# Expert weights laid out by runs of eight rows: the hidden axis of a mixture-of-experts stage is dealt to the partitions in another order

## The chip, the cores and the metric

The kernel runs on one core of a Trainium2 chip, alone. The metric is the time of one execution on the device in microseconds; it was 608.22 us (median of 3 runs, 607.47 to 609.5). A core has five engines: PE (matmuls; its weight loads are shown as PEld), DVE (elementwise and reductions), ACT (activations and copies), POOL (copies and iota here) and SP (issues most of the DMA transfers here).

## What is computed

One decoder layer for 256 tokens of width 1024. A token mixer (three branches, not touched here) ends in a LayerNorm that gives h. Then the mixture of experts, which is what the change is about:

```python
scores = jax.nn.sigmoid((xb @ router_w).astype(jnp.float32))
_, sel = lax.top_k(scores + router_b, TOPK_EXPERTS)            # 4 of 32
...
a, u = jnp.split(jnp.einsum('td,edf->tef', xb, w_gu), 2, axis=-1)   # w_gu: 32 x 1024 x 512
h = jax.nn.silu(a) * u * gates[..., None]
routed = jnp.einsum('tef,efd->td', h, w_dn)                    # w_dn: 32 x 256 x 1024
a_s, u_s = jnp.split(xb @ ws_gu, 2, axis=-1)
return routed + (jax.nn.silu(a_s) * u_s) @ ws_dn
```

All data is float32. The expert weights are 64 MB (gate and up) and 32 MB (down), and every one is read once. The order in which the 1024 inputs are summed, or the 256 hidden values, is free, as long as both factors of a matmul have the same order.

## The kernel before

Each engine has its own program, written out by hand; semaphores order them. The order on an engine is the order of its code.

**The experts.** The 32 experts are worked through as 16 pairs p (`for p in range(NPAIR)` on every engine). Each expert has at most 64 slots for tokens, so a pair fills 128 partitions. For a pair PE runs `up(p)` (L1618, 32 matmuls: 8 blocks k of 128 inputs, two halves, for two experts; x is the stationary operand, the weights are the moving one), then ACT takes SiLU of the gate half (L744, `silu_e`), DVE multiplies it with the up half in PSUM and the gate value (L1220, `hid`), PE transposes `hid` (L1668), ACT copies that (`hidT`, L748), and PE runs `down(p)` (L1634). The result is split into a rounded high part and a low part (`y_high` on ACT L751, `y_low` on DVE L1233), and `add_out` (L1605) spreads both to the tokens with a one-hot matrix, one pair later. Between `up(p)` and the transposes PE has other work: in pairs 0 to 5 a `gather` of 16 matmuls (L1586, which collects the tokens for pairs to come) and in pairs 6 to 15 the first half of `add_out(p-1)`, 4 matmuls.

**The weights.** A load unit is 1 MB, 8 KB in each of 128 partitions. A pair has six: j = 0 to 3 are halves of the gate and up matrix of its two experts, j = 4 and 5 are the down matrices. There is room for 16 units in SBUF, used round robin. SP issues the units in order (`load_unit`, L407 to L413), each pair of units after the wait that says that its place is free (`s_gh` after a half of `up`, `s_dn` after `down`). The units 0 to 13 and 15 are loaded before the experts begin; unit 14 and the 80 from 16 on follow while they run. The views that the loads use are `gu_d` and `dn_d` (L343, L344):

```python
gu_d = w_expert_gu[0].rearrange("e (k p) n -> e p k n", p=P)
dn_d = w_expert_dn[0].rearrange("e (f p) n -> e p f n", p=P)
```

So partition p holds the inputs p, 128+p, 256+p and so on: a unit of the gate and up matrix is four rows of 2 KB in each partition, which lie 256 KB apart in memory; a unit of a down matrix is two rows of 4 KB.

**Ahead of the experts.** When h of a block b of 128 tokens is ready, ACT rounds it (`h_high`, L727) and DVE takes the rest (`h_low`, L1115, written over h itself). These are the parts that `gather` uses, with 128 columns of them as the stationary operand for each block k, and that `add_residual` (L1552) adds to the output banks through a rounded identity, 512 columns at a time. DVE also copies half of the transposed h (L1113), which PE needs for the router (L1559); DVE takes the router's parts from PSUM (L1118) and PE folds them (L1564). The choice of experts, the ranks of their tokens and the one-hot matrices follow on DVE; POOL reads 32 first places into registers (L533) and copies the tokens of each pair (`xw`, L541), for which `up(0)` waits. The shared expert runs beside it on PE (L1533, L1641), with `silu_s` (ACT L732) and `hid_s` (DVE L1186).

A path for an expert with more than 64 tokens (`over`) exists on every engine and is not entered with these inputs.

Of the kernel before, what the change touches and what calls it, by code (L numbers as in the profile page):

```python
# [24 lines left out]
F32 = mybir.dt.float32  # L25
# [7 lines left out]
P = 128  # L33
D = 1024
# [38 lines left out]
def build(nc, x, ln_in_g, ln_in_b, w_in, b_in, conv_dw, conv_b, conv_ln_g, conv_ln_b, w_conv_proj,  # L73
# [7 lines left out]
    with ctx:  # L81
# [105 lines left out]
        def exact_area(name, at, *shape):  # L187
            return exact(name, [P, *shape], pool_at + 4 * at)

        y_high = exact_area("y_high", 0, D)  # L190
        y_low = exact_area("y_low", D, D)
        silu_s = area(0, 2, SEQ)
        hid_s = area(2 * SEQ, 2, SEQ)
        ident_r = exact_area("ident_r", 2048, P)
        fold = area(2048 + P, NE)
        h_high = [exact_area("h_high0", 4256, D), exact_area("h_high1", 2208, D)]
        h_low = exact("h_low", [P, TB, D], h_at)
        window = [area(3232 + 2 * P * i, TB, P) for i in range(2)]
        one_hot = exact_area("one_hot", 3744, TB, SEQ)
        at = 5280  # L200
# [139 lines left out]
            u = 6 * p + j  # L340
            eng.wait_ge(s_un[u % NUNIT // 2], 32 * (u // NUNIT + 1))

        gu_d = w_expert_gu[0].rearrange("e (k p) n -> e p k n", p=P)  # L343
        dn_d = w_expert_dn[0].rearrange("e (f p) n -> e p f n", p=P)  # L344
        COUNT_MAX = SEQ

        def over(eng):
# [43 lines left out]
        @block.sync  # L391
        def _(sp):
            sp.dma_start(h[:, 0, :], x[0, 0:P, :]).then_inc(s_x[0], 16)
            for i, a in enumerate((ln_in_g, ln_in_b)):
                sp.dma_start(ln_rows[8 * i:8 * i + 8, :], a.rearrange("(m p) -> m p", p=P)).then_inc(s_lnr, 16)
            sp.dma_start(slot(0, KD, N_IDX_COLS)[:, :, NH_I:N_IDX_COLS], stream[0][0]).then_inc(s_w[0], 16)

            sp.dma_start(prow[0:32, :], b_in[0, 0:4096].rearrange("(m p) -> m p", p=P)).then_inc(s_par, 16)
            sp.dma_start(prow[32:56, :], b_in[0, COL_GATE:COL_GATE + 3072].rearrange("(m p) -> m p", p=P)).then_inc(s_par, 16)
            for r, a in ((56, conv_b), (60, conv_ln_g), (64, conv_ln_b), (68, hgrn_gamma), (72, hgrn_norm_g)):  # L400
                sp.dma_start(prow[r:r + 4, :], a[0].rearrange("(m p) -> m p", p=P)).then_inc(s_par, 16)

            sp.dma_start(prow[76:78, :], b_in[0, COL_IDX + 128:COL_IDX + 384].rearrange("(m p) -> m p", p=P)).then_inc(s_par, 16)
            for z in range(2):
                sp.dma_start(prow[78:79, 64 * z:64 * z + 64],
                             b_in[0, COL_IDX + 384:COL_IDX + 448].rearrange("(m p) -> m p", p=64)).then_inc(s_par, 16)
            def load_unit(p, j):  # L407
                dst, sem_in = unit(p, j), s_un[(6 * p + j) % NUNIT // 2]
                if j < 4:
                    sp.dma_start(dst.rearrange("p (k n) -> p k n", k=KD // 2),  # L410
                                 gu_d[2 * p + j % 2, :, KD // 2 * (j // 2):KD // 2 * (j // 2 + 1), :]).then_inc(sem_in, 16)
                else:
                    sp.dma_start(dst.rearrange("p (f n) -> p f n", f=2), dn_d[2 * p + j - 4]).then_inc(sem_in, 16)  # L413

            for n, (src, k, w) in enumerate(stream):
                if n == 0:
                    continue
                if n == 16:
                    sp.wait_ge(s_on, 1)
                    load_unit(0, 0)  # L420
                    load_unit(0, 1)
                if n == 18:
                    sp.wait_ge(s_ot, 1)
                    load_unit(0, 2)
                    load_unit(0, 3)
                if n >= WSLOTS:
                    sp.wait_ge(s_turn, free_at[n - WSLOTS])
                sp.dma_start(slot(n, k, w), src).then_inc(s_w[n % WSLOTS], 16)
            for u in (*range(4, 12), 15, 12, 13, 14, *range(16, 6 * NPAIR)):
                p, j = divmod(u, 6)  # L430
                if u < NUNIT:
                    if u == 15:
                        sp.wait_ge(s_turn, free_at[15])
                    elif u == 14:
                        sp.wait_ge(s_sdn, 1)
                    elif u % 2 == 0:
                        sp.wait_ge(s_turn, free_at[16 + (u - 4) // 2])
                else:
                    p_out, j_out = divmod(u - NUNIT, 6)
                    if j_out in (0, 2):  # L440
                        sp.wait_ge(s_gh, 2 * p_out + j_out // 2 + 1)
                    elif j_out == 4:
                        sp.wait_ge(s_dn, 2 * (p_out + 1))
                load_unit(p, j)
            sp.wait_ge(s_gh, 2 * (NPAIR - 2))
            for dst, a in ((ffn_gain, ln_ffn_g), (ffn_bias, ln_ffn_b)):
                sp.dma_start(dst, a[0].rearrange("(a n) -> a n", a=1).to_broadcast((P, D))).then_inc(s_gb3, 16)
            with sp.If(over(sp)):
                sp.wait_ge(s_dn, 2 * NPAIR)

                def load(e):
                    after_first(sp, o_dn, e * 2, e)
                    sp.dma_start(ring[:, 0:SLOT].rearrange("p (k n) -> p k n", k=KD), gu_d[e]).then_inc(o_w, 16)
                    sp.dma_start(ring[:, SLOT:SLOT + 2 * D].rearrange("p (f n) -> p f n", f=2), dn_d[e]).then_inc(o_w, 16)

                load(0)
                with sp.Fori(1, NE) as e:
                    load(e)
            sp.wait_ge(s_y, 1)
            sp.dma_start(out[0, 0:P, :], h[:, 0, :]).then_inc(s_out, 16)  # L460
            sp.wait_ge(s_y, 3)
            sp.dma_start(out[0, P:SEQ, 512:D], h[:, 1, 512:D]).then_inc(s_out, 16)
            sp.wait_ge(s_out, 16 * 3)
# [84 lines left out]
        def _(act):  # L548
# [175 lines left out]
            hT_out(s_h2Tp, s_h2T, 0, 2)  # L724
            for b in range(TB):
                act.wait_ge(s_h2, b + 1)
                nc.scalar.copy(h_high[b][:, :], h[:, b, :]).then_inc(s_hh, 1)  # L727
            hT_out(s_h2Tp, s_h2T, 1, 0)
            act.wait_ge(s_rst, 1)
            nc.scalar.activation(scores.rearrange("p b e -> p (b e)"), banks(1)[:, 0:TB * NE], ACT.Sigmoid).then_inc(s_rsg, 1)  # L730
            act.wait_ge(s_turn, T_SH + 1)
            nc.scalar.activation(silu_s.rearrange("p f t -> p (f t)"), banks(6), ACT.Silu).then_inc(s_ssl, 1)  # L732

            def take_xT(n):
# [32 lines left out]
        def _(dve):  # L767
# [342 lines left out]
            for b in range(TB):  # L1110
                dve.wait_ge(s_h2Tp, b + 1)
                if b == 1:
                    V.tensor_copy(hT[:, 4:8, P:SEQ], banks(1).rearrange("p (k t) -> p k t", k=4)).then_inc(s_h2T[1], 1)  # L1113
                dve.wait_ge(s_hh, b + 1)
                V.tensor_tensor(h_low[:, b, :], h[:, b, :], h_high[b][:, :].bitcast(F32), ALU.subtract).then_inc(s_hl, 1)  # L1115

            dve.wait_ge(s_rl, 1)
            V.tensor_copy(logit_parts, banks(2)[:, 0:SEQ]).then_inc(s_rc, 1)  # L1118
# [98 lines left out]
            for p in range(NPAIR):  # L1217
                dve.wait_ge(s_sl, p + 1)
                dve.wait_ge(s_si, p + 1)
                V.scalar_tensor_tensor(hid, silu_e, slot_info[:, p % 2, 0:1], banks(2)[:, F_E:2 * F_E],  # L1220
                                       ALU.mult, ALU.mult).then_inc(s_hid, 1)
                V.tensor_scalar(token_of[p % 2][:, :], iota_t, slot_info[:, p % 2, 1:2], None, ALU.is_equal).then_inc(s_tk, 1)
                if p + 2 < KD:
# [12 lines left out]
            with dve.If(crowded):  # L1236
                dve.wait_ge(s_add, 2 * TB)
                for b in range(TB):
                    V.tensor_tensor(h2_sum[:, b, :], h_high[b][:, :].bitcast(F32), h_low[:, b, :].bitcast(F32), ALU.add).then_inc(o_h2, 1)
                for b in range(TB):  # L1240
                    dve.wait_ge(o_hTp, b + 1)
                    V.tensor_copy(hT[:, :, b * P:(b + 1) * P], banks(2 * b, 2).rearrange("p (k t) -> p k t", k=KD)).then_inc(o_hT, 1)
                with dve.Fori(0, NE) as e:
# [2 lines left out]
                                    ALU.mult).then_inc(o_h, 1)  # L1246
                    for b in range(TB):
                        dve.wait_ge(o_dn, e * 2 + b + 1)
                        V.tensor_scalar(h[:, b, :], banks(2, 2), g_over[:, b, bass.ds(e, 1)], None, ALU.mult).then_inc(o_sc, 1)
                        dve.wait_ge(o_sc, e * 2 + b + 1)  # L1250
                        V.tensor_tensor(banks(4 + 2 * b, 2), banks(4 + 2 * b, 2), h[:, b, :], ALU.add).then_inc(o_acc, 1)
                    dve.wait_ge(o_acc, e * 2 + 2)

            for half in range(2):
# [21 lines left out]
        def _(pe):  # L1276
# [270 lines left out]
            def add_residual(b):  # L1547
                pe.wait_ge(s_ir, 1)
                pe.wait_ge(s_hl, b + 1)
                for half in range(2):  # L1550
                    for m, part_ in enumerate((h_high[b], h_low[:, b, :])):
                        T.matmul(banks(4 + 2 * b + half), ident_r[:, :], part_[:, half * 512:(half + 1) * 512],  # L1552
                                 start=(m == 0), stop=False)

            pe.wait_ge(s_ro, 32)
# [22 lines left out]
            def gather(n):  # L1578
# [3 lines left out]
                for k in range(4):  # L1582
                    c = slice((4 * (n % 2) + k) * P, (4 * (n % 2) + k + 1) * P)
                    for b in range(TB):
                        for m, part_ in enumerate((h_high[b], h_low[:, b, :])):
                            ins = T.matmul(banks(0, 2)[:, k * SEQ:(k + 1) * SEQ], part_[:, c], one_hot[:, b, :],  # L1586
                                           start=(b == 0 and m == 0), stop=(b == 1 and m == 1))
                ins.then_inc(s_xp, 1)
# [157 lines left out]
```

## Time and profile before

| what | before |
|---|---|
| median of 3 runs | 608.22 us (607.47 to 609.5) |
| the profiled execution: its time | 607.97 us |
| the profiled execution: its span, first to last instruction | 605.9 us |
| PE busy | 586.0 us (97%), 3074 matmuls |
| DVE busy | 269.3 us (44%) |
| ACT busy | 116.5 us (19%) |
| POOL busy | 41.3 us (7%) |
| moved by DMA | 154.27 MB, 255 GB/s over the span |

The profile is of one execution. "Busy" of an engine is the time in which it ran something; for PE the matmuls are pipelined, so that busy time says little of how much waiting there is. In the views a releaser ("<-") is what ended an engine's wait. The expert pairs run from 367.9 us to 593.7 us of the span.

### The profile page before, as it was taken

What the parts mean: (1) busy time and instruction counts of PE and PEld (TensorE: products, weight loads), DVE (VectorE), ACT (ScalarE), POOL (GpSimd) and SP (SyncE); (2) the same over time, 40 slices, a digit from 0 to 9 for tenths busy, and PEclk for the clock granted to TensorE, in tenths of its full rate; (3) what the DMA queues carried; (4) which work ended last, traced back from release to release, by engine and by line L of the source; (5) the groups of instructions that cost most, each with busy time, mean ns of one, the idle gap of its engine ahead of it and who ended that gap; (6) DMA issues with size and microseconds to landing.
All of it is one profiled execution on the core that took longest, in us unless ns stands there. A gap on an engine that the chain in (4) does not pass through costs nothing.

```text
span 605.9 us, 7588 instructions
## 1 busy us (share of the span) xinstructions
PE 586.0 (97%) x3074; PEld 386.4 (64%) x3074; DVE 269.3 (44%) x589; ACT 116.5 (19%) x223; POOL 41.3 (7%) x70
## 2 busy tenths in 40 slices
PE   8999999998999999999999999999999999999983
PEld 6888888846788898888854874544443333334331
DVE  3327999869777831311123563333322222222116
ACT  4221111661411330000001210111111111111110
POOL 4111000000000001000001101101010000011000
PEclk9999999999999999999999999999999999999997
DMA  8996844234300049279065645999999999999991
GB/s 285 390 382 227 282 160 175 80 138 138 140 1 2 1 143 361 80 242 363 2 248 196 251 140 215 376 393 393 393 392 394 394 394 395 394 394 394 394 371 73
DMA packets 66055, 154.27 MB, mean 255 GB/s; under 512 B 2430, under 2 KB 3716, under 8 KB 66020
## 3 DMA queue, kind: packets, MB, share of 16 engines
q1 hardware_dynamic: 63956, 147.91, 66.0%
q0 software_dynamic: 1488, 4.62, 2.4%
q10 hardware_dynamic: 576, 1.25, 0.6%
q8 instruction: 26, 0.43, 0.3%
q14 instruction: 9, 0.07, 0.0%
HBM read 152.70 MB, written 1.06 MB: 254 GB/s over the span
## 4 chain that ended last, share of the span: by engine, by line
PE 84%; DVE 6%; ACT 3%; DMA 2%; SPq 2%; POOLq 1%; issue 1%; POOL 0%; DVEq 0%; ACTq 0%
PE ps L1295 36%; PE ps L1618 17%; PE ps L1634 8%; PE ps L1303 5%; PE ps L1605 5%; DMA ring<-in_w_expert_gu 2%; PE ps L1586 2%; PE ps L1533 2%; PE ps L1308 1%; SPq L410 1%; PE ps L1446 1%; POOLq L533 1%; PE ps L1417 1%; ACT pool L643 1%; PE ps L1594 1%
## 5 line engine op out<-in xcount | busy, mean ns | idle before, releaser
L1295 PE MATMUL ps<-hT,ring 128*128 128x256 f32 x864 | 192.6, 380 | 0.3 <-DVEq L978 0.3
L1295 PEld LDWEIGHTS ps<-hT,ring 128*128 128x128 f32 x864 | 163.0, 190 | 24.1 <-issue 2.2
L1618 PE MATMUL ps<-ring,hT 128*64 128x512 f32 x384 | 85.3, 593 | 2.8 <-DMA ring<-in_w_expert_gu 2.8
L1618 PEld LDWEIGHTS ps<-ring,hT 128*64 128x64 f32 x384 | 28.0, 137 | 57.8 <-issue 53.8
L1220 DVE SCALAR_TENSOR_TENSOR pool<-pool,ps 128x256 f32<-128x256 f32 x16 | 7.7, 481 | 101.1 <-ACT pool L744 101.1
L1233 DVE TENSOR_TENSOR y_low<-ps,y_high 128x512 fp32r<-128x512 f32 x32 | 22.1, 691 | 60.6 <-ACT y_high L751 60.6
L925 DVE SCALAR_TENSOR_TENSOR pool<-pool 128x256 f32<-128x256 f32 x120 | 47.8, 481 | 0.3
L1295 PE MATMUL ps<-pool,ring 128*128 128x256 f32 x192 | 45.3, 379 | 0.0
L1634 PE MATMUL ps<-ring,consts 128*64 128x512 f32 x192 | 43.8, 598 | 0.4 <-ACT consts L748 0.4
L1295 PEld LDWEIGHTS ps<-pool,ring 128*128 128x128 f32 x192 | 36.5, 190 | 5.0
L1033 DVE SCALAR_TENSOR_TENSOR pool<-pool,ps 128x256 f32<-128x256 f32 x16 | 6.7, 421 | 67.9 <-ACT pool L697 67.9
L541 POOL COPY hT<-pool 128x512 f32 x32 | 19.4, 640 | 200.7 <-PE ps L1618 95.1
L751 ACT CAST y_high<-ps 128x512 fp32r<-128x512 f32 x32 | 18.7, 585 | 67.4 <-PE ps L1634 67.4
L1618 PE MATMUL ps<-pool,hT 128*64 128x512 f32 x128 | 28.5, 593 | 0.3 <-POOL hT L541 0.3
L1634 PEld LDWEIGHTS ps<-ring,consts 128*64 128x64 f32 x192 | 12.9, 136 | 24.9 <-issue 24.9
L1605 PE MATMUL ps<-y_high,token_of 128*128 128x512 f32 x64 | 28.1, 440 | 0.3 <-DVE y_low L1233 0.3
L1303 PE MATMUL ps<-ring,pool 128*128 128x512 f32 x64 | 27.8, 592 | 0.0
L697 ACT ACTIVATE pool<-ps,params 128x256 f32<-128x256 f32 x24 | 11.3, 471 | 83.2 <-PE ps L1295 83.2
L744 ACT ACTIVATE pool<-ps 128x256 f32<-128x256 f32 x16 | 6.1, 384 | 109.4 <-PE ps L1618 109.4
L1605 PE MATMUL ps<-y_low,token_of 128*128 128x512 f32 x64 | 25.2, 394 | 0.0
L1303 PEld LDWEIGHTS ps<-ring,pool 128*128 128x128 f32 x64 | 12.1, 190 | 14.4 <-issue 14.3
L1618 PEld LDWEIGHTS ps<-pool,hT 128*64 128x64 f32 x128 | 9.1, 137 | 18.9 <-issue 17.7
(285 smaller groups left out, 606.7 us busy)
## 6 DMA issues: line engine op xcount, KB each, us to landing
ring<-in_w_expert_gu SPq DMA_DIRECT2D x48, 1024.0 KB, 14.4
ring<-in_w_in SPq DMA_DIRECT2D x14, 2048.0 KB, 15.0
ring<-in_w_expert_dn SPq DMA_DIRECT2D x24, 1024.0 KB, 13.8
pool<-in_w_expert_gu SPq DMA_DIRECT2D x16, 1024.0 KB, 11.7
pool<-in_w_expert_dn SPq DMA_DIRECT2D x8, 1024.0 KB, 13.8
ring<-in_w_out SPq DMA_DIRECT2D x2, 2048.0 KB, 14.7
ring<-in_w_att_proj SPq DMA_DIRECT2D x1, 2048.0 KB, 7.6
ring<-in_w_conv_proj SPq DMA_DIRECT2D x1, 2048.0 KB, 7.5
```

What stands on the lines that cost most here:

```text
L541: pool_e.tensor_copy(xw[p % 2][:, :, e * CAP:(e + 1) * CAP], xT[:, :, bass.ds(first_places[2 * p + e], CAP)]).then_inc(s_xw, 1)
L697: nc.scalar.activation(gate_tmp[:, n % 2, :], banks(t % 2)[:, 0:SEQ], ACT.Tanh, scale=0.5, bias=col(B_GATE + 8 * BRANCH[br][0] + m)).then_ ...
L751: nc.scalar.copy(y_high[:, half * 512:(half + 1) * 512], banks(half)).then_inc(s_yh, 1)
L925: ins = V.scalar_tensor_tensor(conv[:, c, :], src, dw[:, c, k:k + 1], conv[:, c, :], ALU.mult, ALU.add)
L1233: V.tensor_tensor(y_low[:, half * 512:(half + 1) * 512], banks(half), y_high[:, half * 512:(half + 1) * 512].bitcast(F32), ALU.subtract).t ...
L1295: ins = T.matmul(dst, w[:, k, c0:c0 + m], src[:, k, :], start=(k == 0), stop=(k == nk - 1))
L1303: ins = T.matmul(dst, src[:, k, b * P:(b + 1) * P], w[:, k, c0:c0 + n], start=(k == 0), stop=(k == nk - 1))
L1533: ins = T.matmul(banks(6 + g)[:, f * SEQ + b * P:f * SEQ + (b + 1) * P], w[:, k, (2 * g + f) * P:(2 * g + f + 1) * P], hT[:, k, b * P:(b + ...
L1586: ins = T.matmul(banks(0, 2)[:, k * SEQ:(k + 1) * SEQ], part_[:, c], one_hot[:, b, :], start=(b == 0 and m == 0), stop=(b == 1 and m == 1))
L1605: ins = T.matmul(banks(4 + 2 * b + half), token_of[p % 2][:, b * P:(b + 1) * P], part_[:, half * 512:(half + 1) * 512], start=False, stop= ...
L1618: ins = T.matmul(banks(2)[e * CAP:(e + 1) * CAP, :], xw[p % 2][:, k, e * CAP:(e + 1) * CAP], w[:, k % 4, :], start=(k == 0), stop=(k == KD ...
L1634: ins = T.matmul(banks(half)[e * CAP:(e + 1) * CAP, :], hidT[:, f * P + e * CAP:f * P + (e + 1) * CAP], w[:, f, half * 512:(half + 1) * 51 ...
```

## The change

The views by which the units are loaded deal the rows to the partitions in runs: partition p now holds the inputs 8p to 8p+7 (and the hidden values 2p and 2p+1), so a unit is one run of 8 KB in each partition. To match, block k of the two parts of h must hold the inputs 8p+k: `h_high` and `h_low` are written through a view (`dealt`) that puts input 8p+k at column 128k+p, 512 bytes from its neighbour's place. `h_low` also reads `h_high` through it, and `add_residual` reads both through it, so that the output banks stay in the natural order. `hid` is written the same way with two blocks. The two parts of h change places with `y_high`, `y_low`, `silu_s` and `hid_s`, which now lie where h was, and ACT waits for the first `h_low` before it writes `silu_s` there. The shared expert and the router still use the natural order.

```diff
-        y_high = exact_area("y_high", 0, D)
-        y_low = exact_area("y_low", D, D)
-        silu_s = area(0, 2, SEQ)
-        hid_s = area(2 * SEQ, 2, SEQ)
+        y_high = exact("y_high", [P, D], h_at)
+        y_low = exact("y_low", [P, D], h_at + 4 * D)
+        silu_s = h[:, 0, 0:2 * SEQ].rearrange("p (f t) -> p f t", f=2)
+        hid_s = h[:, 0, 2 * SEQ:4 * SEQ].rearrange("p (f t) -> p f t", f=2)
...
-        h_low = exact("h_low", [P, TB, D], h_at)
+        h_low = [exact_area("h_low0", 0, D), exact_area("h_low1", D, D)]
+        def dealt(part_):
+            return part_.rearrange("t (k p) -> t p k", k=KD)
+        def in_order(t):
+            return t.rearrange("t (p k) -> t p k", k=KD)
...
-        gu_d = w_expert_gu[0].rearrange("e (k p) n -> e p k n", p=P)
-        dn_d = w_expert_dn[0].rearrange("e (f p) n -> e p f n", p=P)
+        gu_d = w_expert_gu[0].rearrange("e (p k) n -> e p k n", p=P)
+        dn_d = w_expert_dn[0].rearrange("e (p f) n -> e p f n", p=P)
...
-                nc.scalar.copy(h_high[b][:, :], h[:, b, :]).then_inc(s_hh, 1)
+                nc.scalar.copy(dealt(h_high[b][:, :]), in_order(h[:, b, :])).then_inc(s_hh, 1)
...
             act.wait_ge(s_turn, T_SH + 1)
+            act.wait_ge(s_hl, 1)
             nc.scalar.activation(silu_s.rearrange("p f t -> p (f t)"), banks(6), ACT.Silu).then_inc(s_ssl, 1)
...
-                V.tensor_tensor(h_low[:, b, :], h[:, b, :], h_high[b][:, :].bitcast(F32), ALU.subtract).then_inc(s_hl, 1)
+                V.tensor_tensor(dealt(h_low[b][:, :]), in_order(h[:, b, :]), dealt(h_high[b][:, :].bitcast(F32)), ALU.subtract).then_inc(s_hl, 1)
...
-                V.scalar_tensor_tensor(hid, silu_e, slot_info[:, p % 2, 0:1], banks(2)[:, F_E:2 * F_E],
+                V.scalar_tensor_tensor(hid.rearrange("s (f p) -> s p f", f=2), silu_e.rearrange("s (p f) -> s p f", f=2),
+                                       slot_info[:, p % 2, 0:1], banks(2)[:, F_E:2 * F_E].rearrange("s (p f) -> s p f", f=2),
                                        ALU.mult, ALU.mult).then_inc(s_hid, 1)
...
-                    for m, part_ in enumerate((h_high[b], h_low[:, b, :])):
-                        T.matmul(banks(4 + 2 * b + half), ident_r[:, :], part_[:, half * 512:(half + 1) * 512],
+                    for m, part_ in enumerate((h_high[b], h_low[b])):
+                        T.matmul(banks(4 + 2 * b + half), ident_r[:, :], dealt(part_[:, :])[:, half * HP:(half + 1) * HP, :],
                                  start=(m == 0), stop=False)
```

No instruction is added, taken out or moved on any engine. What the order of the built program shows is the shape of the loads on SP, here from the first loads of the experts on. Before, with 128 partitions of 4 rows of 512 (or 2 of 1024) numbers:

```order
L410 DMA pool<-in_w_expert_gu 128x4x512 x2
L428 DMA ring<-in_w_out 128x8x512 x2
L428 DMA ring<-in_w_shared_gu 128x8x512
L428 DMA ring<-in_w_shared_dn 128x2x1024
L413 DMA ring<-in_w_expert_dn 128x2x1024 x2
L410 DMA ring<-in_w_expert_gu 128x4x512 x4
```

And with the change:

```order
L420 DMA pool<-in_w_expert_gu 128x2048 x2
L438 DMA ring<-in_w_out 128x8x512 x2
L438 DMA ring<-in_w_shared_gu 128x8x512
L438 DMA ring<-in_w_shared_dn 128x2x1024
L423 DMA ring<-in_w_expert_dn 128x2048 x2
L420 DMA ring<-in_w_expert_gu 128x2048 x4
```

The order stays; the units of the experts have become one run of 2048 numbers (8 KB) for each partition, and the other loads keep their shapes.

## Rows read from the trace of the kernel before

**Rows 1.** Page, the span in 40 equal slices: DMA's busy tenths and rate.
```profile
DMA  8996844234300049279065645999999999999991
GB/s 285 390 382 227 282 160 175 80 138 138 140 1 2 1 143 361 80 242 363 2 248 196 251 140 215 376 393 393 393 392 394 394 394 395 394 394 394 394 371 73
```

**Rows 2.** Chain of waits, its end: start us, us, what.
```profile
569.60 14.46 DMA ring<-in_w_expert_gu
...
584.11 3.65 PE ps L1618 x16
```

**Rows 3.** Timeline of PE, 543 to 590 us: start, us, line, operation, [idle before].
```profile
544.23 0.51 PE L1605 MATMUL ps<-y_high,token_of 128*128 128x512 f32 x1
...
557.57 0.50 PE L1605 MATMUL ps<-y_high,token_of 128*128 128x512 f32 x1
...
568.19 3.65 PE L1618 MATMUL ps<-ring,hT 128*64 128x512 f32 x16 [0.63 <-DMA ring<-in_w_expert_gu]
571.77 0.50 PE L1605 MATMUL ps<-y_high,token_of 128*128 128x512 f32 x1
...
584.11 3.65 PE L1618 MATMUL ps<-ring,hT 128*64 128x512 f32 x16 [1.69 <-DMA ring<-in_w_expert_gu]
587.69 0.50 PE L1605 MATMUL ps<-y_high,token_of 128*128 128x512 f32 x1
```

**Rows 4.** Windows: stretch, its length, engines' busy us, clock, DMA share, GB/s.
```profile
77.00:79.00 2.00, 2.00 (x11) 1.77 (x10) 2.00 (x6) 0.00 (x0) 0.00 (x0) 1.00 1.01 414
...
573.00:576.00 3.00, 3.00 (x20) 1.51 (x21) 0.21 (x2) 0.37 (x1) 0.00 (x0) 1.00 1.05 388
438.50:440.50 2.00, 2.00 (x11) 0.77 (x12) 0.00 (x0) 0.00 (x0) 0.00 (x0) 1.00 1.04 414
```

**Rows 5.** DMA packets from 573 to 576 us.
```profile
DMA packets 587, 1.16 MB, mean 388 GB/s; under 512 B 19, under 2 KB 19, under 8 KB 587
```

**Rows 6.** DMA packets from 438.5 to 440.5 us.
```profile
DMA packets 229, 0.83 MB, mean 414 GB/s; under 512 B 13, under 2 KB 13, under 8 KB 229
```

**Rows 7.** DMA queues and issues: ACT's queue, and one of its four transfers.
```profile
q10 hardware_dynamic: 576, 1.25, 0.6%
...
consts<-in_c_f ACTq DMA_DIRECT2D x1, 384.0 KB, 7.0
```

**Rows 8.** Line L1220, and who waited for it: ns min/median/max; us, times.
```profile
L1220 DVE SCALAR_TENSOR_TENSOR pool<-pool,ps x16: 479/481/482, 375.4 to 588.2; 128x256 f32<-128x256 f32 x16
...
  PEld ps L1668: 3.1, 10
```

**Rows 9.** Timeline of DVE and PE, 340 to 347 us.
```profile
340.28 1.22 DVE L1115 TENSOR_TENSOR h_low<-h,h_high 128x1024 fp32r<-128x1024 f32 x1
...
341.63 0.69 DVE L1113 COPY hT<-ps 128x512 f32<-128x512 f32 x1
...
342.24 1.22 DVE L1115 TENSOR_TENSOR h_low<-h,h_high 128x1024 fp32r<-128x1024 f32 x1
...
343.31 1.07 PE L1559 MATMUL ps<-hT,pool 128*32 128x256 f32 x16
...
344.45 0.42 DVE L1118 COPY pool<-ps 128x256 f32<-128x256 f32 x1 [0.99 <-PE ps L1559]
...
346.20 0.53 PE L1564 MATMUL ps<-pool 128*128 128x32 f32 x4
```

**Rows 10.** Timeline of ACT and PE, 348 to 368 us.
```profile
348.63 0.60 ACT L732 ACTIVATE pool<-ps 128x512 f32<-128x512 f32 x1 [0.34 <-PE ps L1533]
```

**Rows 11.** Timeline of PE, 363 to 372 us.
```profile
363.27 0.39 PE L1552 MATMUL ps<-h_low,ident_r 128*128 128x512 f32 x1
...
363.50 0.40 PE L1552 MATMUL ps<-h_high,ident_r 128*128 128x512 f32 x1
...
367.89 4.51 PE L1618 MATMUL ps<-pool,hT 128*64 128x512 f32 x20 [0.33 <-POOL hT L541]
```

**Rows 12.** Line L990, which reads and writes parts of rows: ns min/median/max.
```profile
L990 DVE TENSOR_TENSOR pool<-pool x8: 684/684/694, 162.1 to 208.7; 128x512 f32<-128x512 f32 x8
```

More of the change, by code:

```diff
@@ L341, in units_arrived @@
             eng.wait_ge(s_un[u % NUNIT // 2], 32 * (u // NUNIT + 1))
-        gu_d = w_expert_gu[0].rearrange("e (k p) n -> e p k n", p=P)
-        dn_d = w_expert_dn[0].rearrange("e (f p) n -> e p f n", p=P)
+        gu_d = w_expert_gu[0].rearrange("e (p k) n -> e p k n", p=P)
+        dn_d = w_expert_dn[0].rearrange("e (p f) n -> e p f n", p=P)
+        gu_over = w_expert_gu[0].rearrange("e (k p) n -> e p k n", p=P)
+        dn_over = w_expert_dn[0].rearrange("e (f p) n -> e p f n", p=P)
         COUNT_MAX = SEQ
@@ L452, in load @@
                     after_first(sp, o_dn, e * 2, e)
-                    sp.dma_start(ring[:, 0:SLOT].rearrange("p (k n) -> p k n", k=KD), gu_d[e]).then_inc(o_w, 16)
-                    sp.dma_start(ring[:, SLOT:SLOT + 2 * D].rearrange("p (f n) -> p f n", f=2), dn_d[e]).then_inc(o_w, 16)
+                    sp.dma_start(ring[:, 0:SLOT].rearrange("p (k n) -> p k n", k=KD), gu_over[e]).then_inc(o_w, 16)
+                    sp.dma_start(ring[:, SLOT:SLOT + 2 * D].rearrange("p (f n) -> p f n", f=2), dn_over[e]).then_inc(o_w, 16)
                 load(0)
@@ L1238, in _ @@
                 for b in range(TB):
-                    V.tensor_tensor(h2_sum[:, b, :], h_high[b][:, :].bitcast(F32), h_low[:, b, :].bitcast(F32), ALU.add).then_inc(o_h2, 1)
+                    V.tensor_tensor(in_order(h2_sum[:, b, :]), dealt(h_high[b][:, :].bitcast(F32)), dealt(h_low[b][:, :].bitcast(F32)), ALU.add).then_inc(o_h2, 1)
                 for b in range(TB):
@@ L1248, in _ @@
                         dve.wait_ge(o_dn, e * 2 + b + 1)
-                        V.tensor_scalar(h[:, b, :], banks(2, 2), g_over[:, b, bass.ds(e, 1)], None, ALU.mult).then_inc(o_sc, 1)
+                        V.tensor_scalar(h2_sum[:, b, :], banks(2, 2), g_over[:, b, bass.ds(e, 1)], None, ALU.mult).then_inc(o_sc, 1)
                         dve.wait_ge(o_sc, e * 2 + b + 1)
-                        V.tensor_tensor(banks(4 + 2 * b, 2), banks(4 + 2 * b, 2), h[:, b, :], ALU.add).then_inc(o_acc, 1)
+                        V.tensor_tensor(banks(4 + 2 * b, 2), banks(4 + 2 * b, 2), h2_sum[:, b, :], ALU.add).then_inc(o_acc, 1)
                     dve.wait_ge(o_acc, e * 2 + 2)
@@ L1584, in gather @@
                     for b in range(TB):
-                        for m, part_ in enumerate((h_high[b], h_low[:, b, :])):
+                        for m, part_ in enumerate((h_high[b], h_low[b])):
                             ins = T.matmul(banks(0, 2)[:, k * SEQ:(k + 1) * SEQ], part_[:, c], one_hot[:, b, :],
```

## The prediction

> **What bounds the kernel now.** I read the slices of the span first. From the 26th slice to the 38th, which is the run of the 16 expert pairs, DMA is busy throughout and moves 392 to 395 GB/s [rows 1]; nowhere else is that so for long. Next I read the end of the chain of waits: it does not come from PE alone. The last half of `up(15)` at 584.11 us is released by a load of 14.46 us that was itself held up in SP's queue [rows 2]. Last I read PE's own timeline for how much that costs, since a long chain through a load can hide little waiting. Pairs 6 to 13 are equal on PE, 13.34 us each (the first L1605 of a pair at 544.23 and the next at 557.57). The step to the next one is 14.20 us (571.77) and the last is 15.92 us (587.69) [rows 3]. So PE loses 0.86 + 2.58 = 3.44 us to late weights, all of it in the last two pairs. Before that PE sets the pace: loads run behind it by a little in every pair (a pair's 6.29 MB at 394 GB/s take 15.97 us, PE takes 13.34), and the store of 16 units, full when the experts start, lasts until pair 14.
>
> That is the frame: faster loads can give back 3.44 us and no more, since behind them PE is the bound; whatever the change puts on PE's path counts in full.
>
> **The loads.** Units of the gate and up matrices come in rows of 2 KB, those of the down matrices in rows of 4 KB. From 573 to 576 us there are 587 packets with 1.16 MB, about 2 KB each, at 388 GB/s [rows 4, 5]; from 438.5 to 440.5 us there are 229 with 0.83 MB, nearly all of 4 KB, at 414 [rows 4, 6]. A 2 MB load of 4 KB rows earlier, alone on the queues, also moves 414 [rows 4]. With 16 engines a packet of 2 KB thus takes 2048 x 16 / 388 = 84.5 ns, one of 4 KB 158.3 ns: 73.8 ns for each 2 KB, and 10.7 ns for the packet itself. A packet of 8 KB should take 306 ns, 428 GB/s. If the run is cut into packets of 4 KB it stays at 414. I take 414 as the low bound and 428 as the high one; the nearest row is the 4 KB one.
>
> From 368 us on, 81 units (84.9 MB) have to come: at 394 GB/s 215.6 us, which ends at 583.6 us and agrees with the 584.1 us of the chain. At 414 they take 205.1 us, at 428 198.4 us, so 10.5 to 17.2 us are gained on the load side. To take away all of PE's wait it needs 3.44 us, a rate of 400 GB/s. Both bounds pass that; the term is **-3.44 us**, whichever is true. What is late next is PE itself, and SP then waits for places again. SP issues as many loads as before in the same order. That runs of rows are joined to one run is seen in today's trace too: ACT's queue has 576 packets for four transfers of 128 partitions, 512 and 64 for completions, so the 384 KB of constants, six rows of 512 B side by side in each partition, went as 128 packets [rows 7].
>
> **`hid` on DVE (L1220), 16 times.** It writes 256 numbers, now alternately into two blocks, each 512 B from the last. It takes 481 ns today, and PE waited for it before its transposes in 10 pairs, 3.1 us in all [rows 8]; those are pairs 6 to 15, where only four matmuls cover SiLU and `hid`. PE's matmuls there stand as close as they would without that wait, or nearly, so today's cost is nil, but there is no slack: each ns on `hid` is a ns on PE, ten times. In pairs 0 to 5 the gather of 2.1 us covers it. The trace has no write with such a step. Bounds: nothing, as in L990, whose first call reads and writes every second number, and takes 684 ns like the seven that read and write longer pieces [rows 12]; or twice the time for each number. A number costs (1.22 - 0.69) us / 512 = 1.04 ns on DVE [rows 9], so twice is 0.27 us more, 2.7 us in ten pairs. L990 is the nearest row, though with a step of only 8 B; I take **0**, and keep 2.7 us.
>
> **`h_high` and `h_low`.** Two ACT copies and two DVE subtractions of 1024 numbers. At today's price nothing moves: 0. At twice the price, each subtraction takes 1.06 us more. The first then ends at about 342.6 us, L1113 at 343.4 instead of 342.3, and the router's matmuls (343.31) are some 0.15 us late. The second would end at 345.7 and L1118 at 346.1, where PE takes L1564 up at 346.20 anyway, since it has the shared expert's matmuls in between [rows 9]. So 0 to 0.2 us; I take **0**. The one thing that covers the second is that piece of shared expert; without it 1.4 us would show.
>
> **`add_residual` (L1552), 8 matmuls** with a moving operand that steps by 512 B. The first four stand in a gap in which PE waits for the one-hot matrices. The second four stand in front of `shared_down(1)` and `up(0)`; PE starts one every 0.23 us (363.27 and 363.50 are the second and the third), and waits 0.33 us for POOL's tokens ahead of `up(0)` [rows 11]. At twice the price, 4 x 0.23 = 0.92 us less those 0.33: 0 to 0.6 us; I take **0**.
>
> **The new wait on ACT**, for the first `h_low`: that is done at 341.5 us, and the SiLU behind it starts at 348.63 us [rows 9, 10]. 0, and with `h_low` at twice its time still 0. The exchanged places add no other wait: `y_high` is written only after the first `down`, behind all readers of `hid_s`.
>
> **Sum.** The profiled execution took 607.97 us, 0.25 us under the median of the runs; less 3.44 is 604.5, and set against the median **604.8 us**. Its own range is 603.9 (as much lower as the runs scatter among themselves) to 605.8 (with 0.8 us for the parts of h and the residual at twice their price).
>
> **Rivals.**
> 1. *Steps of 512 B cost twice on every engine that takes them, and the gain is paid back.* `hid` +2.7, parts of h +0.2, residual +0.6: 604.8 + 3.5 = 608.3 us, no change. For it: no row shows such a step free. Against it: L990 shows no price for a step of 8 B. The Trainium skill speaks for this one: its page "SBUF — State Buffer" (section "Specifications (TRN2)") says that SBUF is reached in lines of 16 bytes and that full speed needs at least two hits on a line. By that page the sum would be about 608 us. No row here has one hit for each line; L990's step of 8 B gives two, so that its equal time agrees with the page and does not decide. Chance 0.28.
> 2. *Slower: `hid` takes PE's slack several times over.* The place is the same, between `up` and the transposes of pairs 6 to 15. At four times the price for each number `hid` takes 0.8 us more, 8 us in ten pairs; the second `h_low` ends at 349.8 us, 4 us late for the router; the residual adds 2.5: 604.8 + 14.5 = 619 us. It is slower than before from 0.34 us on `hid` (10 x 0.34 = 3.44), and clearly so from 0.52. For it speaks only that the price is unknown. Chance 0.08.
> 3. *The loads do not speed up:* longer runs are not what holds 388 back, or partitions that read 16 KB apart get in each other's way. The built order shows one run of 8 KB, so the change does what it says on the issuing side. With the rate kept: 608.2 us, up to 609 with the costs above. Each 1% less than today's rate is 2.2 us more. Against it: 4 KB rows are 6.7% faster than 2 KB rows three times over [rows 4]. Chance 0.08, of which 0.03 for slower loads.
> 4. *In between:* one of the engines pays in part, 605.8 to 607.2 us. Chance 0.06.
>
> **How the numbers follow.** The forecast has 0.50. A measurement of this kernel can tell about 0.3%, 1.8 us, from no change. Faster: the forecast and half of rival 4, 0.53. Same: rival 1, most of rival 3 and half of rival 4, 0.36. Slower: rival 2 and the rest of 3, 0.11. The range reaches from 603.9 to 609.2 us and so takes in the forecast, rivals 1 and 4 and an unchanged rate with its costs; left out are rival 2 and slower loads, 0.11, and a little beyond the edges.
>
> **What would show it.** Right: the DMA packets of the expert stage fall from about 2 KB to 8 KB (or 4 KB), the rate there rises to 414 or more while it lasts, slices with idle DMA appear before the end, PE's waits for `in_w_expert_gu` vanish, pairs 6 to 15 all take 13.34 us, and L1220 stays at 0.48 us, the `h_low` line at 1.22. Wrong in the step on `hid`: L1220 at 0.75 us and pairs of 13.6 us, which gives rival 1. Wrong in the loads: the last half of `up(15)` still waits for a load. Wrong in the parts of h: the router's matmuls and `up(0)` start later than 343.3 and 367.9 us.

## The result and the profile after

The changed kernel took **606.55 us** (median, 605.76 to 607.23), the kernel before 607.95 us on the same chip: a ratio of 0.998, 95% interval 0.9973 to 0.9986. That is 1.4 us less, where 3.4 were forecast. The span of the profiled execution is 604.8 us, before 605.9. (Lines from here on are those of each kernel: L1630 is `up`, L1617 `add_out`, L1231 `hid`, L1126 `h_low`, L737 `h_high`, L1564 `add_residual`, L1653 `shared_down`, L1545 the shared expert's projections.)

**The loads.** The slices of the span, to be held against [rows 1], and one stretch of windows (its length, the engines' busy us, clock, DMA share, GB/s):

```profile
DMA  9996844133300049279065635999999999999921
GB/s 288 388 382 228 284 168 175 71 139 139 140 1 2 1 148 382 64 233 364 1 261 193 242 140 195 401 391 422 412 421 420 421 423 419 421 423 418 422 88 72
```

```profile
500.00:550.00 50.00, 49.68 (x248) 19.54 (x246) 10.88 (x26) 6.55 (x14) 4.72 (x8) 1.00 1.01 422
```

The packets of the first 20 us of that stretch (before they were of 2 and 4 KB [rows 5, 6]):

```profile
DMA packets 1158, 8.43 MB, mean 422 GB/s; under 512 B 129, under 2 KB 129, under 8 KB 129
```

So all but 129 small ones carry 8 KB each (8.43 MB in 1029 packets). From the 28th slice to the 38th the expert stage moves 412 to 423 GB/s instead of 392 to 395, and in the last two slices DMA is nearly idle: the loads end ahead of PE. No matmul of the experts waits for a weight any more.

**The pairs.** The chain of waits through one pair, up to the `up` of the next (start us, us, what):

```profile
471.31 6.89 PE ps L1630 x32
478.20 0.02 issue
478.22 0.39 ACT pool L755
478.61 0.02 issue
478.64 0.70 DVE pool L1231
479.34 0.04 issue
479.38 0.44 PE ps L1680 x2
...
484.85 1.28 PE ps L1630 x5
```

The same place before, where the chain stayed on PE:

```profile
470.70 6.87 PE ps L1618 x32
477.57 1.13 PE ps L1605 x4
478.70 0.31 PE ps L1668 x2
```

The line of `hid`, and who waited for it:

```profile
L1231 DVE SCALAR_TENSOR_TENSOR pool<-pool,ps x16: 673/682/687, 375.8 to 587.0; 128x256 f32<-128x256 f32 x16
...
  PEld ps L1680: 5.1, 10
```

`hid` takes 682 ns where it took 481 [rows 8], and PE waits for it in ten pairs, as before. The path now leaves PE there: SiLU on ACT and `hid` on DVE take longer than the four matmuls of `add_out` beside them. From one `up` to the next are 13.54 us (471.31 to 484.85), where the pairs 6 to 13 had 13.34 [rows 3].

**The start of the experts.** DVE's two `h_low`, then PE's timeline:

```profile
339.82 1.99 DVE L1126 TENSOR_TENSOR h_low<-h,h_high 128x1024 fp32r<-128x1024 f32 x1
341.69 0.69 DVE L1124 COPY hT<-ps 128x512 f32<-128x512 f32 x1
342.30 1.99 DVE L1126 TENSOR_TENSOR h_low<-h,h_high 128x1024 fp32r<-128x1024 f32 x1
```

```profile
334.74 5.52 PE L1545 MATMUL ps<-hT,ring 128*128 128x128 f32 x48
...
342.85 1.07 PE L1571 MATMUL ps<-hT,pool 128*32 128x256 f32 x16
...
345.74 0.53 PE L1576 MATMUL ps<-pool 128*128 128x32 f32 x4
...
352.79 0.73 PE L1564 MATMUL ps<-h_high,ident_r 128*128 128x512 f32 x1
...
354.81 0.36 PE L1598 MATMUL ps<-one_hot,h_high 128*128 128x256 f32 x1
...
362.54 0.80 PE L1564 MATMUL ps<-h_high,ident_r 128*128 128x512 f32 x1
...
364.67 3.62 PE L1653 MATMUL ps<-ring,h 128*128 128x512 f32 x8
368.22 1.08 PE L1630 MATMUL ps<-pool,hT 128*64 128x512 f32 x4
```

The same places of PE before, as far as [rows 9, 11] don't have them:

```profile
335.20 5.52 PE L1533 MATMUL ps<-hT,ring 128*128 128x128 f32 x48
...
353.25 0.47 PE L1552 MATMUL ps<-h_high,ident_r 128*128 128x512 f32 x1
...
355.26 0.36 PE L1586 MATMUL ps<-one_hot,h_high 128*128 128x256 f32 x1 [0.84 <-DVE one_hot L1165]
...
362.93 0.50 PE L1552 MATMUL ps<-h_high,ident_r 128*128 128x512 f32 x1
...
363.96 3.60 PE L1641 MATMUL ps<-ring,pool 128*128 128x512 f32 x8
```

Executions reach this stage at slightly different times (333.9 to 335.3 us over all the kernels of this study), so I count from the shared expert's first projection. The router's matmuls start 8.11 us later in both (342.85 - 334.74; 343.31 - 335.20), although `h_low` takes 1.99 us instead of 1.22. The first four residual matmuls take 2.02 us to the gather, before 2.01: they are longer and fill the 0.84 us in which PE waited there. The second four take 2.13 us instead of 1.03, and the wait of 0.33 us for POOL behind them is gone [rows 11]. `up(0)` starts 33.48 us after the projection, before 32.69: **0.79 us later**.

So the rows give -3.44 (late weights), +2.0 (ten times 0.20 on `hid`), +0.8 (start): -0.6 us. The spans differ by 1.1, of which 0.46 is the earlier start of this stage; the medians differ by 1.4. The profiled execution of the change took 606.96 us, 0.4 above the median of its runs.

### The profile page after: what moved, and what is told of

The parts are those of the page before. It is cut to its first block, busy times and chain, and to the rows that moved or that the text cites. A ratio compares the mean times of both kernels' runs of the same rounds, so it can differ in the third digit from the quotient of the medians.

```text
span 604.8 us, 7589 instructions
## 1 busy us (share of the span) xinstructions
PE 588.2 (97%) x3074; PEld 386.4 (64%) x3074; DVE 271.3 (45%) x589; ACT 118.3 (20%) x223; POOL 41.4 (7%) x70
## 3 DMA queue, kind: packets, MB, share of 16 engines
q10 hardware_dynamic: 576, 1.25, 0.6%
## 4 chain that ended last, share of the span: by engine, by line
PE 89%; DVE 6%; ACT 3%; issue 1%; DVEq 0%; ACTq 0%
PE ps L1307 36%; PE ps L1630 18%; PE ps L1646 9%; PE ps L1315 5%; PE ps L1617 4%; PE ps L1598 3%; PE ps L1545 2%; PE ps L1320 1%; PE ps L1458 1%; DVE pool L1231 1%; PE ps L1653 1%; PE ps L1680 1%; PE ps L1429 1%; PE ps L1606 1%; PE ps L1564 1%
## 5 line engine op out<-in xcount | busy, mean ns | idle before, releaser
L1630 PE MATMUL ps<-ring,hT 128*64 128x512 f32 x384 | 84.8, 592 | 0.0
L1630 PEld LDWEIGHTS ps<-ring,hT 128*64 128x64 f32 x384 | 28.0, 137 | 54.4 <-issue 54.4
L1231 DVE SCALAR_TENSOR_TENSOR pool<-pool,ps 128x256 f32<-128x256 f32 x16 | 10.9, 682 | 98.5 <-ACT pool L755 98.5
L1044 DVE SCALAR_TENSOR_TENSOR pool<-pool,ps 128x256 f32<-128x256 f32 x16 | 6.7, 421 | 67.9 <-ACT pool L707 67.9
L1630 PE MATMUL ps<-pool,hT 128*64 128x512 f32 x128 | 28.5, 593 | 0.0
L1617 PE MATMUL ps<-y_high,token_of 128*128 128x512 f32 x64 | 28.1, 439 | 0.3 <-DVE y_low L1245 0.3
L1617 PE MATMUL ps<-y_low,token_of 128*128 128x512 f32 x64 | 25.2, 394 | 0.0
L1630 PEld LDWEIGHTS ps<-pool,hT 128*64 128x64 f32 x128 | 9.1, 137 | 18.5 <-issue 17.7
```

The source lines that it names most:

```text
L1231: V.scalar_tensor_tensor(hid.rearrange("s (f p) -> s p f", f=2), silu_e.rearrange("s (p f) -> s p f", f=2), slot_info[:, p % 2, 0:1], bank ...
L1617: ins = T.matmul(banks(4 + 2 * b + half), token_of[p % 2][:, b * P:(b + 1) * P], part_[:, half * 512:(half + 1) * 512], start=False, stop= ...
L1630: ins = T.matmul(banks(2)[e * CAP:(e + 1) * CAP, :], xw[p % 2][:, k, e * CAP:(e + 1) * CAP], w[:, k % 4, :], start=(k == 0), stop=(k == KD ...
```

## The experiments

Theory: the loads give back all of PE's wait; `hid` and the residual, whose steps of 512 B are not free, take 2.8 us of it. Rivals: the loads give back less than 3.4 us, or the start is late for another reason.

**The loads alone** (the kernel before with the two views changed).

```diff
-        gu_d = w_expert_gu[0].rearrange("e (k p) n -> e p k n", p=P)
-        dn_d = w_expert_dn[0].rearrange("e (f p) n -> e p f n", p=P)
+        gu_d = w_expert_gu[0].rearrange("e (p k) n -> e p k n", p=P)
+        dn_d = w_expert_dn[0].rearrange("e (p f) n -> e p f n", p=P)
```

> The kernel before, with the two views of the loads alone changed (runs of 8 KB); h's parts and hid stay in the old order, so weights and inputs no longer belong together: the output is not the layer's, the work is the same. Theory: the loads alone give back all of PE's wait, 3.44 us, and the changed kernel lost part of that to the steps of 512 B; 604.5 us beside 608.0 of before, pairs 6 to 15 at 13.34 us, no wait for weights. Rival: loads at 421 GB/s give less than that in themselves (PE slowed beside faster loads, or weights late for another reason): 606.5 us, as the changed kernel.

603.89 us, ratio 0.994 (0.9927 to 0.9954), 3.8 us less. Chain of waits, two pairs' `up`, and the start in PE's timeline:

```profile
470.61 6.87 PE ps L1618 x32
483.96 6.87 PE ps L1618 x32
```

```profile
335.10 5.52 PE L1533 MATMUL ps<-hT,ring 128*128 128x128 f32 x48
...
367.80 1.51 PE L1618 MATMUL ps<-pool,hT 128*64 128x512 f32 x6 [0.33 <-POOL hT L541]
```

Pairs of 13.35 us to the end, no wait for weights, `up(0)` 32.70 us after the projection. The forecast's term for the loads holds; the changed kernel gave 2.4 us (by the ratios) to 2.7 us (by the medians) of it away.

**The steps alone** (the changed kernel with those two views put back).

> The changed kernel with the loads as before (rows of 2 and 4 KB); h's parts and hid stay dealt, so the output is not the layer's, the work is the same. Theory: the stepped writes and reads cost PE 2.1 us in hid and 0.8 us ahead of up(0); the loads still end last, so the 2.1 us disappear in the 3.44 us that PE waits, and only the late start shows: 608.7 us, with L1220's line at 0.68 us. Rival (steps cost nothing on the whole): 608.0 us.

608.36 us, ratio 1.0013 (1.0004 to 1.0022): by the ratio 0.8 us more, not 2.8, as the theory had it. The end of PE's timeline:

```profile
572.89 0.50 PE L1617 MATMUL ps<-y_high,token_of 128*128 128x512 f32 x1
...
584.11 3.65 PE L1630 MATMUL ps<-ring,hT 128*64 128x512 f32 x16 [1.05 <-DMA ring<-in_w_expert_gu]
587.69 0.50 PE L1617 MATMUL ps<-y_high,token_of 128*128 128x512 f32 x1
```

`hid` takes 680 ns, pairs 13.55 us and the start 33.47 us, all as with the change. But a slower PE gives the late loads time. The last half of `up(15)` starts at 584.11 us, as before [rows 3]. The last pair takes 14.80 us (572.89 to 587.69) where the others take 13.55, so 1.25 us of the 3.44 us of waits are left. So the two parts do not add up by themselves. With slow loads the steps are nearly paid for by waits that shrink; only once the loads are fast do they count in full.

**The down weights and `hid` as before** (the gate and up weights in runs of 8 KB, the down weights in rows of 4 KB, no steps on `hid`).

```diff
-        dn_d = w_expert_dn[0].rearrange("e (p f) n -> e p f n", p=P)
+        dn_d = w_expert_dn[0].rearrange("e (f p) n -> e p f n", p=P)
...
-                V.scalar_tensor_tensor(hid.rearrange("s (f p) -> s p f", f=2), silu_e.rearrange("s (p f) -> s p f", f=2),
-                                       slot_info[:, p % 2, 0:1], banks(2)[:, F_E:2 * F_E].rearrange("s (p f) -> s p f", f=2),
+                V.scalar_tensor_tensor(hid, silu_e, slot_info[:, p % 2, 0:1], banks(2)[:, F_E:2 * F_E],
```

> The changed kernel, with the down matrices loaded in rows of 4 KB and hid written in one piece as before; gate and up stay in runs of 8 KB. Theory: hid returns to 0.48 us, pairs 6 to 15 to 13.34 us, and the loads (421 and 414 GB/s) still pass the 400 that PE needs: 2.1 us less than the changed kernel, 604.4 us. Rival (hid's time is not what sets the pairs, the loads are): 606.5 us or more.

604.81 us, ratio 0.9957 (0.9943 to 0.997). `hid` is back at 481 ns, pairs at 13.35 us, the rate at 417 GB/s.

**`hid`'s steps on its reads** (same result in `hid`; it is written from front to back, and `silu_e` and PSUM are read at steps of 8 B).

```diff
-  V.scalar_tensor_tensor(hid.rearrange("s (f p) -> s p f", f=2), silu_e.rearrange("s (p f) -> s p f", f=2),
+  V.scalar_tensor_tensor(hid.rearrange("s (f p) -> s f p", f=2), silu_e.rearrange("s (p f) -> s f p", f=2),
```

> The changed kernel, hid computed block after block: it is written in one piece, and SiLU's result and the up half in PSUM are read with a step of 8 B. Theory: a step of 8 B is free, as in the level stage of before (0.684 us for 512 numbers with and without it), so hid is 0.48 us and the kernel 604.4 us. Rival: a stepped operand costs wherever it stands, on reads too: hid 0.68 us, 606.5 us; or PSUM's reads alone cost and hid lies in between.

604.54 us, ratio 0.9953 (0.994 to 0.9967). The groups of DVE (busy us, mean ns):

```profile
L1231 DVE SCALAR_TENSOR_TENSOR pool<-pool,ps 128x256 f32<-128x256 f32 x16 | 7.7, 481 | 98.4 <-ACT pool L755 98.4
```

A step of 8 B costs nothing, from SBUF or from PSUM; the one of 512 B on the write cost 0.20 us for 256 numbers. That settles `hid`: 2.0 us in ten pairs.

**The residual from h itself** (one fp32 matmul per bank that reads h in its natural order, in place of two on its rounded parts at steps; since h must then outlive `silu_s` and `hid_s`, these lie elsewhere and ACT's new wait is left out).

```diff
-  for m, part_ in enumerate((h_high[b], h_low[b])):
-      T.matmul(banks(4 + 2 * b + half), ident_r[:, :], dealt(part_[:, :])[:, half * HP:(half + 1) * HP, :],
+  T.matmul(banks(4 + 2 * b + half), ident, h[:, b, half * 512:(half + 1) * 512], start=True, stop=False)
```

> The changed kernel, but the residual is added by one matmul per bank that reads h itself in its natural order (fp32, which the trace of before shows one every 0.45 us at 512 columns: L1641, 8 in 3.60), in place of two that read h_high and h_low at steps of 512 B, one every 0.50 us. hid still steps in its writes. Theory (the stepped residual reads cost the start of the expert stage about 0.8 us): the time between add_residual's first matmul and the shared expert's down projection falls from 2.1 to about 0.9 us, the first pair's up projection starts about 0.8 us earlier and waits for POOL again as it did before; pairs stay at 13.55 us; about 605.7 us against 606.55 for the change. Rival (POOL's selection of the slots sets the start in any case, and the 0.8 us are scatter of that execution): the same as the change within 0.2 us, about 606.5.

606.24 us, ratio 0.9974 (0.9964 to 0.9984), where 605.7 us were expected; the expectation missed. PE's timeline:

```profile
361.67 1.98 PE L1562 MATMUL ps<-h,consts 128*128 128x512 f32 x4
363.49 3.60 PE L1650 MATMUL ps<-ring,pool 128*128 128x512 f32 x8
367.02 2.37 PE L1627 MATMUL ps<-pool,hT 128*64 128x512 f32 x10
```

Two fp32 matmuls leave four records, one every 0.455 us; I had taken a record for a matmul. (In the same way the 32 records of an `up` are those of 16 matmuls, 8 blocks for two experts.) They take 1.82 us, not 0.9, which is 0.31 less than the stepped ones, and `up(0)` starts 33.15 us after the projection, 0.33 less. The ratios differ by 0.36 us, which their intervals don't resolve. No wait for POOL came back. So the time of this kernel did not tell theory and rival apart.

**The residual without steps** (the version with `hid`'s steps on its reads, one edit more; h's two parts are still written at steps).

```diff
-  T.matmul(banks(4 + 2 * b + half), ident_r[:, :], dealt(part_[:, :])[:, half * HP:(half + 1) * HP, :],
+  T.matmul(banks(4 + 2 * b + half), ident_r[:, :], part_[:, half * 512:(half + 1) * 512],
```

> The version that read all loads in runs of 8 KB with hid's steps on its reads (604.54 us, ratio 0.9953), with one edit: the residual reads h_high and h_low as they lie, without steps (its columns of the residual stand in the dealt order, so the output is not the layer's; the work is the same). h_high and h_low are still written at steps. Theory (the second half of the stepped residual reads costs the start 1.1 us, of which 0.33 goes into the wait for POOL that stood there before; the h writes cost nothing): from the stage's projection at L1545 to the first pair's up projection 32.7 us in place of 33.4, with the wait for POOL back; 603.9 us, ratio about 0.994. Rival (the longer writes of h_high and h_low delay the start): 33.4 us as before, 604.5 us, ratio 0.9953.

603.95 us, ratio 0.9942 (0.9929 to 0.9956). PE's timeline:

```profile
335.25 5.52 PE L1545 MATMUL ps<-hT,ring 128*128 128x128 f32 x48
...
364.05 3.59 PE L1653 MATMUL ps<-ring,h 128*128 128x512 f32 x8
367.93 7.09 PE L1630 MATMUL ps<-pool,hT 128*64 128x512 f32 x32 [0.30 <-POOL hT L551]
```

The start is back at 32.68 us, with the wait for POOL, and the time at that of the loads alone. Here the trace decides, since the intervals of the times overlap: the longer writes of `h_high` and `h_low` (still 1.98 to 1.99 us) cost nothing; the residual cost all of the start.

**Both repairs** (`hid`'s steps on its reads, the residual from h).

> All weight loads in runs of 8 KB, hid written contiguously with its reads at steps of 8 B, the residual from h itself in its natural order; only h_high and h_low are still written at steps of 512 B. Theory (the loads give back all 3.4 us of waits; hid's steps took 2.1 of it and the residual's 0.6 to 0.8; the two h writes are covered): pairs at 13.35 us, the first pair's up projection starts with a wait for POOL, and the whole is that of the kernel before with its loads alone changed, 603.9 us (603.5 to 604.2). Rival (h_high and h_low, each about 0.8 to 0.9 us longer, delay the start too, and the residual is not what cost it): 604.5 to 604.8, as where the residual still steps.

604.08 us, ratio 0.9935 (0.9922 to 0.9949): the lowest of those that compute the whole layer, though not apart from the others with `hid` repaired, and some 2.5 us better than the change. Its pairs take 13.35 us and its start 33.16, 0.46 more than with the loads alone, for the reason seen with the residual from h; the wait for POOL that was expected did not come back, and the time does not resolve this.

**h at steps of 32 B on reads** (that version, with h's two parts written from front to back).

```diff
-  nc.scalar.copy(dealt(h_high[b][:, :]), in_order(h[:, b, :])).then_inc(s_hh, 1)
+  nc.scalar.copy(h_high[b][:, :].rearrange("t (k p) -> t k p", k=KD), h[:, b, :].rearrange("t (p k) -> t k p", k=KD)).then_inc(s_hh, 1)
...
-  V.tensor_tensor(dealt(h_low[b][:, :]), in_order(h[:, b, :]), dealt(h_high[b][:, :].bitcast(F32)), ALU.subtract).then_inc(s_hl, 1)
+  V.tensor_tensor(h_low[b][:, :].rearrange("t (k p) -> t k p", k=KD), h[:, b, :].rearrange("t (p k) -> t k p", k=KD),
+                  h_high[b][:, :].bitcast(F32).rearrange("t (k p) -> t k p", k=KD), ALU.subtract).then_inc(s_hl, 1)
```

> As the version with all loads in runs of 8 KB, hid's steps on its reads and the residual from h, but h_high and h_low are also written contiguously, and h is read at steps of 32 B instead (8 numbers of 4 B; hid's reads step only 8 B). Theory A (what costs is a step beyond some width, on a read as on a write): the copy into h_high stays at about 1.98 us and the subtraction into h_low at about 1.99 us. Theory B (only written steps cost, or only steps far above 32 B): they fall back to 1.05 and 1.22 us, those of the kernel before. The whole time is the same under both, since neither is waited for: within 0.3 us of the version with the written steps, 603.6 to 604.2 us.

604.34 us, ratio 0.9938 (0.9923 to 0.9953). The groups of ACT and DVE:

```profile
L737 ACT CAST h_high<-h 128x1024 fp32r<-128x1024 f32 x2 | 4.2, 2086 | 8.9 <-DVE h L818 8.9
L1125 DVE TENSOR_TENSOR h_low<-h,h_high 128x1024 fp32r<-128x1024 f32 x2 | 4.1, 2050 | 0.0
```

Theory A holds: a read at steps of 32 B is as dear as the steps of 512 B (1.98 and 1.99 us with the change).

**Gate and up weights in runs of 4 KB** (the kernel before, two neighbouring rows to a partition).

```diff
+        gu_two = w_expert_gu[0].rearrange("e (a p w) n -> e p a (w n)", p=P, w=2)
```

> The kernel before, with only the experts' gate and up weights read differently: two neighbouring rows of the weight to a partition, so runs of 4 KB in place of 2 KB; the down weights stay at 4 KB as before. (The rows of the weight no longer stand by the numbers that they belong to, so the output is not the layer's; the work is the same.) Theory (the wait goes as soon as a pair's 5.24 MB land within its 13.1 us of work, which needs 400 GB/s, and 4 KB packets moved at 414 GB/s in the stretches of before): no wait for weights, rate in the expert stage about 414 GB/s, pairs 13.35 us, 603.9 us as with 8 KB. Rival (packets of 4 KB among others do not hold 400 GB/s over the whole stage): part of the waits stay, 604.8 to 606.5 us.

603.8 us, ratio 0.9933 (0.9919 to 0.9946). One stretch of the windows:

```profile
500.00:550.00 50.00, 50.00 (x250) 19.74 (x248) 11.59 (x27) 7.14 (x16) 4.72 (x8) 1.00 1.03 409
```

409 GB/s, a little less than the 414 of the short stretches of before [rows 4] and above the 400 needed. For the loads, runs of 4 KB would have done. With two neighbouring rows to a partition, h would have to be dealt by twos, at steps of 8 B on its reads; a whole kernel of that kind was not run.

**The dealing in the gather** (the kernel before with all loads in runs of 8 KB and `hid`'s steps on its reads; h's two parts as before; the gather's weight loads take every eighth column).

```diff
-  c = slice((4 * (n % 2) + k) * P, (4 * (n % 2) + k + 1) * P)
+  kk = 4 * (n % 2) + k
...
-  ins = T.matmul(banks(0, 2)[:, k * SEQ:(k + 1) * SEQ], part_[:, c], one_hot[:, b, :],
+  ins = T.matmul(banks(0, 2)[:, k * SEQ:(k + 1) * SEQ], part_.rearrange("t (p k) -> t k p", k=KD)[:, kk, :], one_hot[:, b, :],
```

> All loads in runs of 8 KB, hid's steps on its reads, and h's two parts left in their natural order as in the kernel before (contiguous writes, contiguous residual); the dealing is done in the gather, whose weight loads take every eighth column of h_high or h_low, at steps of 32 B. 128 matmuls of 256 columns, one every 0.118 us, each with such a load of 128 columns. Theory A (a stepped weight load hides under the matmul before it): 603.9 us, ratio about 0.994, first pair's up projection 32.7 us after the start of the stage's projection, the gather's matmuls still one every 0.118 us. Theory B (a load of 128 columns at steps of 32 B takes twice its time or more and is no longer hidden): the gather's matmuls stand farther apart; each 0.05 us more costs 128 times 0.05, 6.4 us, in all, so 607 us or more.

619.66 us, ratio 1.0204 (1.019 to 1.0218). The group of weight loads, and two neighbours on PE's timeline:

```profile
L1589 PEld LDWEIGHTS ps<-one_hot,h_low 128*128 128x128 f32 x64 | 21.7, 338 | 0.1
```

```profile
355.62 0.41 PE L1589 MATMUL ps<-one_hot,h_high 128*128 128x256 f32 x1
355.86 0.40 PE L1589 MATMUL ps<-one_hot,h_low 128*128 128x256 f32 x1
```

Theory B holds: a load takes 338 ns (188 with whole columns), and the matmuls stand 0.242 us apart instead of 0.118. 128 times 0.124 is 15.9 us, and the kernel is 15.8 us above the loads alone: nearly nothing of it is hidden.

## Why the prediction was wrong

- *The frame* (PE is the bound behind the loads, 3.44 us can be given back) was right: 3.8 us for the loads alone, interval 2.8 to 4.4. (The 392 to 395 GB/s begin with the 27th slice; the 26th is at 376 [rows 1]. Nothing hangs on it.)
- *The rate*, between 414 and 428 GB/s, was right: 421. The 414 that it took for 4 KB was 5 above what 4 KB held over the stage.
- *`hid`: "I take **0**"* is **the step that failed**, and the larger of two. Each `hid` measured 0.20 us more, ten times: 2.0 us. The working behind it was sound (no slack on PE in pairs 6 to 15), and so was the upper bound of 2.7; the choice between the bounds went by the nearest row, L990 [rows 12]. That row was true, a step of 8 B is free, but it was of another kind than 512 B. The price for a number is 0.201 / 256 = 0.79 ns, where twice was taken as 1.04. The Trainium skill's page "SBUF — State Buffer" (section "Specifications (TRN2)") says that full speed needs at least two hits on a 16-byte line. The runs agree: steps of 8 B, with two numbers on such a line, cost nothing; those of 32 B and 512 B, with one at a time, cost about the same (2.05 and 1.99 us on DVE's subtraction).
- *`add_residual`: 0, at most 0.6,* is the second miss: 0.79 us. The stepped matmul takes 0.50 us instead of 0.23, a little more than twice, and took the wait for POOL as described. That the first four are covered by the gap held (2.02 and 2.01 us).
- *The parts of h: 0* held by its cover, not by its price. The steps cost 1.6 times on DVE and 1.9 times on ACT, and neither the router nor `up(0)` is later for it.
- *The new wait: 0* held.

The result is rival 4 in size, but by rival 1's mechanism: two engines pay on the path, `hid` at three quarters of rival 1's price for a number and the residual at a little more than its price (0.79 us against 0.6). The rows give 0.6 us less than before, which is smaller than the measured 1.4 (interval 0.9 to 1.6). The profiled execution of the change lies 0.4 us above its median. Whether PE waits longer for weights in the unprofiled executions of before is not known; what makes up the difference stays open.

## What to carry to other kernels

A layout that makes a load contiguous moves the steps to an engine. Ask for each rearranged operand how far apart its neighbours now lie: at 8 B it was free here, at 32 B and more it took 1.4 to 2.1 times as long (16 B was not tried), and what counts then is whether that engine has slack at that place. Put the small step on the read (8 B between two values) and not the large one on the write; and take only as long a run as the bound needs: here the loads needed 4 KB.

## What the runs showed of the hardware

Prices of operands at steps of 512 B (the weight load: 32 B), against the same operation without steps: ACT's copy of 1024 numbers 1.05 to 1.98 us, DVE's subtraction 1.22 to 1.99, `hid` 0.481 to 0.682, a matmul with a moving operand of 512 columns 0.23 to 0.50, a weight load of 128 columns 188 to 338 ns. The copy cost about this much with the step on its write (512 B) and on its read (32 B, 2.09 us). The subtraction did so too, with the step on its write and one read (512 B) and on one read alone (32 B, 2.05 us). A read of PSUM at steps of 8 B was free for DVE (481 ns). ACT, DVE and both operands of PE all pay, PE's moving operand most (a little more than twice). Packets of 8 KB moved 421 GB/s, of 4 KB 409, of 2 KB with 4 KB among them 394.
